# Issuing the loads and stores of the weight-block sums from SyncE in place of ScalarE in a hybrid attention layer

### Which function is being tuned?

```python
h = rmsnorm(x, ln_gain)
q_a, k_a, v_a, g_a, b_c, c_c, x_c, g_c, q_m, g_m = split(h @ w_in)
o_a = swa_sink_attention(q_a, k_a, v_a, q_norm_a, k_norm_a, sinks, bias)
o_c = short_gated_conv(b_c, c_c, x_c, conv_w)
o_m = memory_cross_attention(q_m, rmsnorm(mem, mem_ln_gain), w_mem_kv, q_norm_m, k_norm_m)
mixed = concatenate([silu(g_a) * o_a, silu(g_c) * o_c, silu(g_m) * o_m])
x = x + mixed @ w_out
```

### Which lines change?

The load and the store of the sums move from ScalarE's list to SyncE's. ScalarE issued them at the end of a slot's work; SyncE issues them ahead of the probability transfers and the weight load of its place, three (load) and four (store) places further on in its list than ScalarE's slot. In a place with both, the store comes first. Waits, transfers and the slots of the sums on GpSimd stay.

```diff
-T_LOAD_AT = {7: 0, 12: 1, 18: 2, 24: 3, 29: 4, 34: 5, 39: 6, 44: 7}
+T_LOAD_AT_SLOT = {7: 0, 12: 1, 18: 2, 24: 3, 29: 4, 34: 5, 39: 6, 44: 7}
 T_SUM_AT = {8: (0, 0), 9: (0, 2), 14: (1, 0), 15: (1, 2), 19: (2, 0), 22: (2, 2), 25: (3, 0), 26: (3, 2),
             30: (4, 0), 31: (4, 2), 35: (5, 0), 36: (5, 2), 40: (6, 0), 41: (6, 2), 45: (7, 0),
             46: (7, 2)}
-T_STORE_AT = {10: 0, 16: 1, 23: 2, 27: 3, 32: 4, 37: 5, 42: 6, 47: 7}
+T_STORE_AT_SLOT = {10: 0, 16: 1, 23: 2, 27: 3, 32: 4, 37: 5, 42: 6, 47: 7}
+T_LOAD_POS = {s + 3: n for s, n in T_LOAD_AT_SLOT.items()}
+T_STORE_POS = {s + 4: n for s, n in T_STORE_AT_SLOT.items()}
...
+            def t_load(g, n):
+
+                sp.wait_ge(k_turned, g + 3)
+                sp.wait_ge(t_stored, 16 * (SB_SLOTS * g + n))
+                for half in range(2):
...
+                    sp.dma_start(stage[:, :, :].rearrange("p (h n) c -> p h n c", h=2)[:, :, half, :],
+                                  src[:, col:col + 512].rearrange(
+                                      "(h k p) c -> k p h c", h=2, p=P)[n]).then_inc(t_in, 16)
+
+            def t_store(g, n):
+
+                sp.wait_ge(t_step, 4 * (SB_SLOTS * g + n + 1))
+                sp.dma_start(w_sums[g, :, P * n:P * n + P, :].rearrange("s p c -> p s c"),
+                              stage[:, :, :]).then_inc(t_stored, 16)
...
+                            if at + s in T_STORE_POS:
+                                t_store(g, T_STORE_POS[at + s])
+                            if at + s in T_LOAD_POS:
+                                t_load(g, T_LOAD_POS[at + s])
                             if g == GROUPS - 1 and at + s in LAST_LOAD_POS:
                                 last_load(at + s)
                             if GROUP_SLOTS * g + at + s in MOVE_POS:
...
-                    if s in T_STORE_AT:
-                        t_store(g, T_STORE_AT[s])
-                    if s in T_LOAD_AT:
-                        t_load(g, T_LOAD_AT[s])
```

More of the change, by code:

```diff
@@ L609, in load_queries @@
                              q_rows[kind].rearrange("i p x -> p i x")).then_inc(q_in[kind], 16)
+            def t_load(g, n):
+                sp.wait_ge(k_turned, g + 3)
+                sp.wait_ge(t_stored, 16 * (SB_SLOTS * g + n))
+                for half in range(2):
+                    if g < 2:
+                        src, col = w_in, GATE_COLUMNS[g][half]
+                    else:
+                        src, col = w_out, 1024 * (g - 2) + 512 * half
+                    sp.dma_start(stage[:, :, :].rearrange("p (h n) c -> p h n c", h=2)[:, :, half, :],
[5 more added lines that the diff above has]
+                              stage[:, :, :]).then_inc(t_stored, 16)
             def last_load(pos):
@@ L944, in rows_store @@
                               ungated[:, 4 * quarter:4 * quarter + 4, :]).then_inc(rows_stored, 16)
[L946 to L963, removed]
             def values_kv(g, slots):
```

### What did one profiled run look like?

One profiled execution on the slowest core, in us unless ns is written; L12 is line 12 of the kernel. 1 busy time (PEld: TensorE's weight loads), 2 busy tenths in 40 slices (PEclk: granted clock), 3 DMA queues, 4 the chain that ended last, 5 costly groups with the idle time before them and its releaser, 6 DMA issues.

```text
span 2754.4 us, 33797 instructions
## 1 busy us (share of the span) xinstructions
PE 2626.1 (95%) x12092; PEld 2148.6 (78%) x12092; DVE 1811.2 (66%) x2220; ACT 1260.2 (46%) x2661; POOL 1815.4 (66%) x1238
## 2 busy tenths in 40 slices
PE   8999899998999989998899999999999999999999
PEld 6876678876888767786687788877888888878887
DVE  4347675376654666555666785787767785788767
ACT  6344353454443544434444444443444445444443
POOL 6667567775677655777654477675767577676766
PEclk9999999999999999999899999999999999999999
DMA  8556756766666566656668733347445733334444
GB/s 256 162 199 217 228 172 201 248 201 215 184 199 238 186 216 201 202 187 214 218 204 230 267 92 100 92 144 223 159 129 165 236 93 99 94 106 146 158 127 144
DMA packets 323851, 492.26 MB, mean 179 GB/s; under 512 B 17942, under 2 KB 134756, under 8 KB 317540
## 3 DMA queue, kind: packets, MB, share of 16 engines
q1 hardware_dynamic: 209076, 299.25, 35.8%
q10 hardware_dynamic: 114608, 190.85, 20.1%
HBM read 367.61 MB, written 97.25 MB: 169 GB/s over the span
## 4 chain that ended last, share of the span: by engine, by line
PE 49%; DVE 21%; issue 8%; DMA 8%; ACT 7%; POOL 4%; SPq 2%; ACTq 1%; DVEq 0%
PE acc L1801 5%; PE acc L1803 5%; PE acc L1805 5%; PE acc L1729 5%; PE acc L1730 5%; PE acc L1731 5%; DMA probs_t<-blocks_t 4%; DVE a_lo L1619 3%; POOL w_lo L720 2%; DVE s_sum L1614 2%; DVE blocks_t L1487 2%; SPq L595 2%; ACT probs L1025 2%; DVE probs L1478 2%; DMA xt<-in_x 1%
## 5 line engine op out<-in xcount | busy, mean ns | idle before, releaser
L720 POOL TENSOR_TENSOR w_lo<-raw,w_hi 128x512 fp32r<-128x512 f32 x896 | 1306.9, 1473 | 874.2 <-ACT w_hi L845 871.5
L845 ACT ACTIVATE w_hi<-raw 128x512 fp32r<-128x512 f32 x896 | 545.6, 627 | 783.1 <-PE ps_o L1805 255.1
L1729 PE MATMUL acc<-w_hi,h_hi 128*128 128x512 f32 (+1 forms) x1024 | 378.6, 370 | 8.6 <-POOL w_lo L720 8.6
L1730 PE MATMUL acc<-w_lo,h_hi 128*128 128x512 f32 (+1 forms) x1024 | 374.0, 365 | 0.0
L1731 PE MATMUL acc<-w_hi,h_lo 128*128 128x512 f32 (+1 forms) x1024 | 373.5, 365 | 0.0
L1729 PE MATMUL acc<-h_hi,w_hi 128*128 128x512 f32 x768 | 319.8, 416 | 7.1 <-DVE early L1536 6.3
L1730 PE MATMUL acc<-h_lo,w_hi 128*128 128x512 f32 x768 | 306.6, 399 | 0.0
L1731 PE MATMUL acc<-h_hi,w_lo 128*128 128x512 f32 x768 | 306.2, 399 | 0.0
L1619 DVE TENSOR_TENSOR a_lo<-s_sum,a_hi 128x512 fp32r<-128x512 f32 x192 | 226.1, 1212 | 37.7 <-ACT a_hi L1123 34.3
L1729 PEld LDWEIGHTS acc<-w_hi,h_hi 128*128 128x128 f32 x1024 | 194.8, 190 | 46.0 <-POOL w_lo L720 14.5
L1731 PEld LDWEIGHTS acc<-w_hi,h_lo 128*128 128x128 f32 x1024 | 194.8, 190 | 31.2
(11 more groups left out here) (272 smaller groups left out, 5458.9 us busy)
## 6 DMA issues: line engine op xcount, KB each, us to landing
raw<-in_w_in SPq DMA_DIRECT2D x256, 512.0 KB, 4.4
raw<-w_sums SPq DMA_DIRECT2D x128, 512.0 KB, 3.7
w_sums<-stage ACTq DMA_DIRECT2D x32, 1024.0 KB, 4.5
probs_t<-blocks_t SPq DMA_DIRECT2D x384, 64.0 KB, 2.4
raw<-in_w_out SPq DMA_DIRECT2D x48, 512.0 KB, 3.6
xt<-in_x ACTq DMA_DIRECT2D x16, 1024.0 KB, 10.4
stage<-in_w_in ACTq DMA_DIRECT2D x32, 512.0 KB, 4.7
h_rows<-early ACTq DMA_DIRECT2D x16, 1024.0 KB, 7.5
```

Of the source, the lines that this page charges most:

```text
L720: nc.gpsimd.tensor_tensor(w_lo[:, at, :], raw[:, slot_mod, HALF * half:HALF * half + HALF], w_hi[:, at, :].bitcast(F32), ALU.subtract).the ...
L845: nc.scalar.activation(w_hi[:, 2 * (slot_mod % 2) + half, :], raw[:, slot_mod, HALF * half:HALF * half + HALF], ACT.Copy).then_inc(hi_read ...
L1729: nc.tensor.matmul(dst, st[0], mv[0], start=first, stop=False)
L1730: nc.tensor.matmul(dst, st[0], mv[1], start=False, stop=False)
```

### How long did it take before?

| what | us |
|---|---|
| median time | 2759.11 (2759.09 to 2759.14) |
| time of the profiled execution | 2756.15 |
| span of the profiled execution | 2754.4 |
| TensorE matmul busy | 2626.1 (95%) |
| ScalarE busy | 1260.2 (46%) |
| GpSimd busy | 1815.4 (66%) |
| SyncE's queue q1, ScalarE's queue q10 | 299.25 MB, 190.85 MB |

### What happened to the run time?

Slower: a run takes 2.8% more time than it did.

The changed kernel takes 2836.55 us (2833.93 to 2839.16, 2 runs) against 2759.11 us, a ratio of 1.0281 with a 95% interval of 1.0256 to 1.0306. The profiled execution has a span of 2837.2 us, 82.8 us more than before.

What follows compares the result with a forecast made beforehand. TensorE, busy 95%, is held in attention by a chain starting with SyncE's probability transfers. Delays of 25 to 30 us per token group, 60% counted, about 16 us times 4 groups, add 65 us: 2825 us, range 2775 to 2890.

Steps and rivals of the forecast that it cites:

- The probability transfers are at the edge: Attention stage: ScalarE already waited 123.1 us for these transfers, TensorE 62.8 us for the split; a late one is mostly lost time.
- At place 27: Block 2's store, block 3's load and slot 21's unit's transfers meet in SyncE's list: a delay of 11 us.
- At place 31: In SyncE's list the store waits until 602.55, where the transfers went at 598.70: 4 us with its issue.
- Places 41, 46/47 and 51: The same meeting of store, load and transfers in SyncE's list, some 3 us each, estimated from row spacing.
- Three places hurt: With the offsets, three places in SyncE's list delay probability transfers; the text then costs 27, 31, and 41, 46/47 and 51.
- 25 to 30 us of delay in each group, 60% counted: Delays per token group; 60% counted because other engines have idle time and TensorE partly catches up: about 16 us.
- 16 us a group, 65 us in all: Loss counted in the attention stage: about 16 us in each token group, times 4 groups, 65 us.
- One to three microseconds more from queueing behind a megabyte: Probability transfers also queue behind a 1 MB store or load in the same queue: 1 to 3 us more.
- About 2745 us if the waits came to nothing: Not-slower case: GpSimd's sums finish earlier against the probability chain, only ScalarE's saved issues and waits remain: about 2745 us.

### Why was the prediction right?

The main cause is the wait that SyncE takes in order, ahead of the transfers of attention's probabilities. The changed kernel makes SyncE wait 338.3 us for finished sums and 70.2 us for stores to land, and TensorE's own wait for the probabilities grew by 72.6 us, from 62.8 to 135.4. With every load two places and every store but the last of a group one place further on in SyncE's list, and nothing else changed, these waits of SyncE fell to 151.4 us and the kernel took 2742.4 us, 0.55% less than the kernel before, where the change took 2836.6 us, 2.81% more. With only the waits put into SyncE's list of the kernel before, and every transfer left where it was, the kernel took 2816.5 us, 2.06% more. In that run some 14 us of delay, an estimate from the starts of ScalarE's splits, came at a unit whose transfers were not held.

A place is a position in SyncE's list within one token group.

- *Forecast 2825 us, slower, in 2775 to 2890.* It came to 2836.6 us. The direction and the mechanism held; two terms and one reading of the schedule did not, as said below.
- *The probability transfers are at the edge, so that a late one is mostly lost time.* Held for a little over half. Before the change ScalarE already waited 123.1 us for them, and after it one wait of 15.05 us on ScalarE became 10.81 us of idle TensorE. But of the delays that the places put in, 58% was left at the end of the groups.
- *At place 27, where a store, a load and a unit's probabilities meet, these go 11 us late.* Held: the unit's split was 12.6 us later in the mean of the groups, of which the next unit gave 6.2 us back. In the second group the transfers were issued 29.95 us later than before, and the split of the unit before was 19.0 us later, so 10.95 us are this place's. With the transfers put first at this place alone the kernel took 2811.9 us, some 23 us less than the change.
- *At place 31 the store holds them 4 us.* Held: 5.0 us.
- *Places 41, 46/47 and 51 cost 3 us each, as the same meeting of store, load and transfers.* The sum came near, 11.4 us for 9, and the parts did not: 2.9, 1.9 and 6.6 us. At 41 and 51 only a store meets the transfers. The rows from which the 3 us were estimated show places 27 and 31 alone, so that the sum came near is in part luck.
- *Three places hurt.* The forecast's own list has five, and left out place 37, which cost 4.5 us. There the load waits for the landing of the store of place 36, issued at 670.06 in the second group, until 675.22, and the transfers go at 676.93 behind it. With the loads back on ScalarE this step fell to 0.9 us.
- *25 to 30 us of delay in each group, 60% counted.* The delays at the six meeting places and the small one at place 33 sum to 34.4 us a group (12.6 + 5.0 + 0.9 + 4.5 + 2.9 + 1.9 + 6.6), and 20 us a group remained at the last unit (80.2 / 4). The share is near, 58%. The sum is larger than forecast, by about what place 37 cost. The forecast's places give 24 us, and 30 only if the queueing is counted at several of them, which it does not say.
- *16 us a group, 65 us in all.* The delays came to 20 us a group, 80.2 in all. In TensorE's own time the same loss is 64.1 us more outside matmuls and 18.7 us more in the same 12092 matmuls: the mean granted clock fell from 0.981 to 0.968, and behind the long stall matmuls of one shape started every 0.43 us, then every 0.23 us. The forecast had no term for this clock. That its 65 us and the 64.1 us agree is luck, as the delays it summed hold both.
- *One to three microseconds more from queueing behind a megabyte.* Seen at place 27: in the second group the four transfers landed 3.4 to 4.4 us after their issue where it was 2.1 to 2.2 us before. What it is worth in the kernel's time was not isolated. With the transfers first in each place, and queue and bytes those of the change, the kernel took 2773.7 us, 0.67% over before. With the places moved on and the transfers first it took 2736.4 us, and with the places moved on but the loads and stores still ahead of the transfers 2742.4 us; the intervals of the two ratios overlap. So queueing by itself is a small term.
- *About 2745 us if the waits came to nothing and only ScalarE's saved issues and waits remained.* The two kernels with later places came near it, at 2742.4 and 2736.4 us, but that ScalarE's freed list is what they gained by is not shown. In the kernel with the transfers first the probabilities also landed earlier, at one unit 2.1 to 2.4 us after their issue in place of 2.2 to 6.5 us.

The Trainium skill says in "DMA: Bandwidth & Descriptors", section "Anatomy of one DMA — SWDGE (gpsimd) path", that DMA engines do not wait on semaphores, and that any wait is taken by the issuing sequencer before dispatch. The runs agree for SyncE's list: adding only the waits to it, with every transfer left where it was, cost 2.06%. In the section "Issuing engines are not separate DMA queues" of that page the Trainium skill says that a second issuer saves issue time only. No run here isolates that saving. The place of a wait in the issuer's list moved this kernel between 0.55% faster and 2.81% slower than before.

### What carries over to other kernels?

Before a load or store goes to another issuer, ask which time-critical transfers stand behind it in that list, and when its semaphore comes against when the list reaches it. A transfer that waits for something late belongs behind the urgent ones, or further on; two transfers of which one waits for the other's landing want a place between them. If the urgent chain already shows waits in the profile, much of a held-up issue is lost (58% here), and the slower clock behind a long stall adds to it.

### What was not expected of the hardware?

- Nearly a quarter of the extra time is slower matmuls and not idle time: 18.7 of 82.8 us, for the same matmuls.
- With only the waits added, 3.4 us a group were lost before any probability transfer was held. In the first group three weight loads, held by the wait, went out together at 174.34, and ScalarE waited 5.89 us for a load of `x` on its own queue in place of 2.20 us. That the one caused the other was not tested.
- Small transfers of 64 KB landed 2.2 to 6.5 us after their issue when the other queue issued a megabyte 0.22 us later, after 3.4 to 4.4 us when a megabyte stood ahead of them in the same queue, and after 2.1 to 2.4 us when it stood behind them there. Each is one place in one trace.
